# The order of token split and second weight unit at the head of each expert

**Profile.** One profiled execution on the slowest core, in us unless ns is written; L12 is line 12 of the kernel. 1 busy time (PEld: TensorE's weight loads), 2 busy tenths in 40 slices (PEclk: granted clock), 3 DMA queues, 4 the chain that ended last, 5 costly groups with the idle time before them and its releaser, 6 DMA issues.

```text
span 1565.3 us, 22300 instructions
## 1 busy us (share of the span) xinstructions
PE 1513.3 (97%) x8692; PEld 1303.3 (83%) x8692; DVE 1103.5 (71%) x970; ACT 915.8 (59%) x848; POOL 69.4 (4%) x101
## 2 busy tenths in 40 slices
PE   7999999899998999999899999999999999999995
PEld 7889999899998889999678787887878788787884
DVE  5646466444445646466688888888888888888886
ACT  5545444434334544444477777777777777777773
POOL 4000000200000000000100000000000000000200
PEclk9999999899999999999999999999999999999998
DMA  7543443755525544342897998989889898998991
GB/s 317 189 158 139 139 166 140 305 193 188 187 73 224 182 147 157 135 162 75 332 372 302 376 396 322 418 332 379 371 345 420 331 380 351 364 419 332 364 420 55
DMA packets 60733, 417.02 MB, mean 266 GB/s; under 512 B 7248, under 2 KB 7344, under 8 KB 12416
## 3 DMA queue, kind: packets, MB, share of 16 engines
q1 hardware_dynamic: 54864, 397.43, 65.3%
q0 software_dynamic: 5808, 18.73, 3.1%
HBM read 405.06 MB, written 11.01 MB: 266 GB/s over the span
## 4 chain that ended last, share of the span: by engine, by line
PE 95%; DVE 2%; issue 1%; ACT 1%; DMA 1%; POOL 0%; POOLq 0%; DVEq 0%; ACTq 0%
PE ps L1472 30%; PE ps L1474 29%; PE ps L1473 29%; PE ps L1803 1%; PE ps L1575 1%; PE ps L1600 1%; PE ps L1576 1%; DMA merged<-in_gain 1%; DVE hn L938 0%; PE ps L1586 0%; DVE w_lo L1239 0%; PE ps L1810 0%; DVE xs_lo L1267 0%; DVE act_lo L946 0%; ACT w_hi L799 0%
## 5 line engine op out<-in xcount | busy, mean ns | idle before, releaser
L1239 DVE TENSOR_TENSOR w_lo<-raw,w_hi 128x2048 fp32r<-128x2048 f32 x261 | 598.2, 2292 | 107.6 <-ACT w_hi L799 104.3
L799 ACT CAST w_hi<-raw 128x2048 fp32r<-128x2048 f32 x260 | 497.4, 1913 | 210.0 <-PE ps L1474 210.0
L1472 PE MATMUL ps<-act_hi,w_hi 128*128 128x256 f32 x1120 | 319.9, 286 | 1.5 <-DVE act_lo L946 1.5
L1473 PE MATMUL ps<-act_lo,w_hi 128*128 128x256 f32 x1120 | 317.8, 284 | 0.0
L1474 PE MATMUL ps<-act_hi,w_lo 128*128 128x256 f32 x1120 | 317.7, 284 | 0.0
L1472 PE MATMUL ps<-w_hi,xs_hi 128*128 128x512 f32 x708 | 287.1, 405 | 10.7 <-DVE xs_lo L1267 7.7
L955 DVE TENSOR_TENSOR w_lo<-raw,w_hi 128x2048 fp32r<-128x2048 f32 x80 | 182.7, 2290 | 143.5 <-ACT w_hi L611 143.5
L1473 PE MATMUL ps<-w_lo,xs_hi 128*128 128x512 f32 x708 | 279.2, 394 | 0.0
L1474 PE MATMUL ps<-w_hi,xs_lo 128*128 128x512 f32 x708 | 279.1, 394 | 0.0
L611 ACT CAST w_hi<-raw 128x2048 fp32r<-128x2048 f32 x80 | 152.3, 1908 | 163.8 <-PE ps L1474 161.0
L1472 PEld LDWEIGHTS ps<-act_hi,w_hi 128*128 128x128 f32 x1120 | 215.8, 193 | 5.3 <-issue 2.6
(11 more groups left out here) (312 smaller groups left out, 1695.6 us busy)
## 6 DMA issues: line engine op xcount, KB each, us to landing
raw<-in_moe_gu SPq DMA_DIRECT2D x174, 1024.0 KB, 9.0
raw<-in_moe_w SPq DMA_DIRECT2D x88, 1024.0 KB, 8.4
raw<-in_mix_w SPq DMA_DIRECT2D x80, 1024.0 KB, 4.9
raw<-in_dense_gu SPq DMA_DIRECT2D x22, 1024.0 KB, 4.8
raw<-in_dense_w SPq DMA_DIRECT2D x11, 1024.0 KB, 4.8
x_rows<-zeros POOLq DMA_DIRECT2D x8, 512.0 KB, 9.1
xtok<-x_rows POOLq DMA_DIRECT2D x7, 512.0 KB, 8.1
y_rows<-yrow POOLq DMA_DIRECT2D x7, 512.0 KB, 8.7
```

The costliest lines, as they stand in the source:

```text
L799: act.copy(w_hi[:, slot, :], src).then_inc(e_hi[t], 1)
L1239: dve.tensor_tensor(w_lo[:, slot, :], raw[:, 3 * t + fs, :] if src is None else src, f32(w_hi[:, slot, :]), ALU.subtract).then_inc(e_lo[t], 1)
L1472: pe.matmul(o, a_hi, b_hi, start=start, stop=False, skip_group_check=True)
L1473: pe.matmul(o, a_hi, b_lo, start=False, stop=False, skip_group_check=True)
```

**Starting point.**

| what | value |
|---|---|
| time, median of 3 (lowest, highest) | 1566.94 us (1566.39, 1567.06) |
| profiled execution: its own time, its span | 1566.83 us, 1565.3 us |
| PE busy | 1513.3 us, 97% of the span |
| DVE busy | 1103.5 us, 71% |
| ACT busy | 915.8 us, 59% |
| PE's share of the chain that ended last | 95% |
| granted TensorE clock over the span | 0.99 |
| 97 us from 1058 us on (one expert): PE, DVE, ACT busy | 95.71, 84.16, 71.12 us |
| the same stretch: granted clock, DMA share, GB/s | 1.00, 0.91, 368 |

**Computes.**

```python
def swiglu(h, w1, w3, w2):
    return (jax.nn.silu(h @ w1) * (h @ w3)) @ w2

def moe_swiglu(h, w_router, w1, w3, w2):
    logits = (h @ w_router).astype(jnp.float32)
    top_vals, top_idx = lax.top_k(logits, TOP_K)
    top_w = jax.nn.softmax(top_vals, axis=-1)
    gate = jnp.sum(jax.nn.one_hot(top_idx, N_EXPERTS, dtype=jnp.float32) * top_w[..., None], axis=-2)
    out = jnp.zeros_like(h)
    for e in range(N_EXPERTS):          # w1, w3: 1024 x 2816; w2: 2816 x 1024
        out = out + gate[..., e:e + 1] * swiglu(h, w1[e], w3[e], w2[e])
    return out
```

**Modification.** In the loop over experts, ScalarE and VectorE both had split the two gate/up units of step 0 and then the tokens. Now each splits unit 0, then the tokens (on ScalarE the silu of the expert before stays ahead of them), and then unit 1. TensorE's order is as before.

```diff
@@ ScalarE, expert(e, opening, by_rows)
                 fresh = isinstance(e, int) and e == 0
                 if not fresh:
-                    step_gu(e, 0, 0, 0)
+                    half_gu(0, e, 0, 0, 0)
                 if not opening:
                     silu_of(e - 1, NF - 1, (NF - 1) % 3)
                 tokens_hi(e)
+                if not fresh:
+                    half_gu(1, e, 0, 0, 0)
                 if not opening:
                     step_w2(e - 1, NF - 2, 3, 0)
                     hidden_hi(e - 1, NF - 2)
@@ VectorE, expert(e, ew, opening, by_rows)
                 fresh = isinstance(e, int) and e == 0
                 if not fresh:
-                    step_gu(e, 0, 0)
+                    half_gu(0, e, 0, 0)
                 tokens_lo(e)
+                if not fresh:
+                    half_gu(1, e, 0, 0)
                 if not opening:
                     hidden(e - 1, NF - 1, (NF - 1) % 3)
```

**Outcome.** Faster: a run takes 0.6% less time than it did.

The kernel after the change took 1557.47 us (median; 1556.63 to 1558.27), the kernel before 1567.0 us in the same runs: 9.5 us less. The ratio is 0.994, with a 95% interval of 0.9923 to 0.9957. The profiled execution took 1557.55 us, with a span of 1556.0 us, 9.3 us under the span before.

What follows compares the result with a forecast made beforehand. The prediction took TensorE as the bound, with one regular stop at each expert head. Ending the stops gives 7.7 us, the pipeline refill 1.3 us, together 9.0 us: 1558.0 us, range 1555.8 to 1561.5.

Steps and rivals of the forecast that it cites:

- What bounds it: Expert loop: TensorE sets the pace; its one regular stop, 1.10 us at each expert head, 7.7 us over seven, goes.
- When the tokens are ready: Head of an expert: both token halves cast by about 1055.5 and subtracted by about 1056.7, over a microsecond ahead of TensorE.
- The price on the second unit: Head of an expert: second weight unit subtracted to 1059.8, some 1.5 us later; TensorE wants it at 1060.7, 0.9 us to spare.
- The refill: First matmul after the stop at each head: pipeline refilling costs some 0.2 us a head, 1.3 us in all, also saved.
- The other step that failed: Head of an expert: ScalarE casts the second unit (1054.05 to 1055.97) before the tokens; casting tokens first helps end the stop.
- The way to slower: Head of an expert: token and second-unit work run end to end, 0.9 us more a head, 1573 us; chance of slower 0.03.

**Why the time fell, and what the prediction had right and wrong.**

The main cause: ahead of each of seven experts TensorE stopped for 1.10 us until VectorE had subtracted the tokens, and VectorE had a 2.29 us weight subtraction ahead of them that TensorE did not need until later. With the tokens first the stop is gone. The kernel went from 1567.0 to 1557.47 us, and an expert from 96.8 to 95.4 us, all of it now TensorE's busy time. VectorE's new order alone does it: with only that part of the change the kernel took 1557.23 us. ScalarE's new order alone made it 13.3 us slower (1580.17 against 1566.9 us).

- **What bounds it.** The prediction took TensorE as the pace and its one regular stop, 7.7 us over seven experts, as what could be won. That held: the waits for the token subtraction fell from 7.7 us to none, and no wait took their place. DMA, of which it said that TensorE has no wait behind it, carried 374 instead of 369 GB/s in these stretches.
- **When the tokens are ready.** It had both token halves subtracted 2.9 us after the first token transpose (1056.7 against 1053.80); measured 2.84 us (1054.27 against 1051.43).
- **The price on the second unit.** It had the second unit 6.0 us after that point and 0.9 us to spare; measured 5.83 and 0.85 us. It had TensorE free 0.25 us late, since it took the end of the last transposes (1057.85) for the start of the next matmul, which without a stop follows their start (1057.47) after 0.13 us. The hidden and w2 subtractions behind that unit were to slip by 0.3 us; they slipped by 0.14 us, and no wait of TensorE came of it.
- **The refill.** It gave some 0.2 us a head to a pipeline that fills again after a stop, as the first matmul takes 0.50 us there, 1.3 us in all. The busy time of an expert fell by 0.29 us, 2.0 us in all. With it the sum is 7 x 1.39 = 9.7 us instead of 9.0, against 9.5 us measured between the medians. The reason given failed: without a stop the same matmul still takes 0.48 us. Of the 0.29 us, 0.25 are the part of the hidden transposes' record (0.38 us) that lies under the next matmul when that starts 0.13 us into it, the same 0.25 us by which the prediction had TensorE free too late. That the term came near its size is luck.
- **The other step that failed.** The prediction counted ScalarE's cast of the second unit ahead of the tokens among the reasons of the stop, and ScalarE's new order as part of the cure. It is not needed: with VectorE's new order alone the tokens arrive later, but still 0.17 us before TensorE wants them. ScalarE's part buys slack, and no time: tokens wholly ready about 1.0 us ahead instead of one half ready 0.17 us ahead, and 0.85 instead of 0.24 us on the second unit.
- **The way to slower.** It feared that token work and second unit would run end to end on the two engines. They did not: VectorE was on the tokens from 1052.99 to 1054.27 while ScalarE cast the unit from 1053.02 on.

Why one part alone does harm is a matter of order too. When ScalarE casts the second unit later and VectorE still takes that unit first, VectorE stands idle for 1.90 us with the tokens behind it, and TensorE's stop grows from 1.10 to 2.44 us a head. The Trainium skill, TensorE: Matmul & The Clock Gate, in the section "Architectural detail: the array is 16× 32×32, not 1× 128×128", calls the queues of ScalarE and VectorE strictly first in, first out. The traces agree: in that kernel both token halves were cast at 1157.63, but VectorE stood idle until the second unit's cast let it start at 1159.47, and reached the tokens at 1161.68.

**What to carry to other kernels.**

When the bottleneck engine waits for a short result, look at what stands ahead of it in the stream of the engine that makes it, and sort that stream by the time at which the bottleneck wants each result. Write down for each postponed piece how long it may slip: here 2.29 us of weight work could go behind 1.28 us of token work because the first unit kept TensorE busy for 2.9 us. Where two engines work in a chain, look at the order of the last one first: here it alone carried the gain, and the new order on the first alone made the last one wait with ready work behind it.

**What was not expected of the hardware.**

With ScalarE's new order alone TensorE stood idle for 2.44 us at each of seven heads, and at three of them its granted clock was halved at the end of the stop (1.00 to 0.50, that is from 2.4 to 1.2 GHz): a matmul of 512 columns took 0.63 instead of 0.39 us, and the expert became 1.5 us longer on top of the longer stop. The seven stops of 1.10 us in the kernel before never showed it: the granted clock is 1.00 in its expert stretches. Why only every second of the longer stops was followed by the lower clock stays open. The Trainium skill, TensorE: Matmul & The Clock Gate, in the section "What's actually happening", has these two levels and lets TensorE's idleness bring on the lower one; the trace agrees, with granted clocks of 1.00 and 0.50 around the stop.

A stop also costs more than the idle time that the profile shows for it, at full clock too: 0.29 us a head here on top of 1.10 us. It hides in the busy time, since 0.25 us of the record of the transposes ahead of the stop lies under the next matmul where there is no stop.
